# Moving sums of squares to GpSimd and reordering small products in a two-layer recurrent decoder trunk

## The edit

GpSimd adds the squares: tiles 1 to 7 one after the other into tile 0 for the norms ahead of the dense SwiGLU and of layer 1 (`add_squares`), and the two tiles of each head in layer 0; TensorE then multiplies one tile (one for each head) with ones (`head_col`). Layer 1's denominators are read on VectorE behind all eight samples and not after the third. The normaliser steps on TensorE stand in three places, and the samples' decay and scores behind the first state update. Layer 0's three score tiles use banks 3, 7, 3 and not bank 3 alone. Three products of constants go at the start, two are added ahead of the ranks of the router and two behind them.

```diff
--- before.py
+++ after.py
@@ -113,7 +113,7 @@
             use(l + f"kt{tt}", 4 + layer + tt)
         if layer == 0:
             for tt in range(TT):
-                use(l + f"sc{tt}", 3)
+                use(l + f"sc{tt}", (3, 7, 3)[tt])
         else:
             for hf in range(2):
                 use(f"L1sc0{hf}", 3 + hf)
@@ -412,6 +412,8 @@
         v_chain = sem("v_chain")
         a_chain = sem("a_chain")
         sq_ready = sem("sq_ready")
+        sq_added = sem("sq_added")
+        osq_added = sem("osq_added")
         inv_ready = sem("inv_ready")
         h_ready = sem("h_ready")
         rbc_ready = sem("rbc_ready")
@@ -792,8 +794,22 @@
                 gp.wait_ge(*copied(f"L0us{b}a"))
                 gp.wait_ge(*copied(f"L0us{b}b"))
                 gp.dma_start(S_s[0, b].rearrange("h k v -> k h v"), Ss[b]).then_inc(S_stored, 16)
+            for h in range(GH):
+                gp.wait_ge(osq_ready, h + 1)
+                gp.tensor_tensor(sq0[:, 2 * h, :], sq0[:, 2 * h, :], sq0[:, 2 * h + 1, :], ALU.add).then_inc(osq_added, 1)
+
+            def add_squares(i):
+
+                for kt in range(1, KT):
+                    gp.wait_ge(sq_ready, KT * i + kt + 1)
+                    n = (KT - 1) * (i - 1) + kt
+                    gp.tensor_tensor(hT[:, 0, :], hT[:, 0, :], hT[:, kt, :], ALU.add).then_inc(sq_added, 1)
+                    gp.wait_ge(sq_added, n)
+
+            add_squares(1)
             gp.wait_ge(S_stored, S_DONE)
             gp.wait_ge(prompt_S_stored, 16)
+            add_squares(2)
 
 
             def load_C(b):
@@ -930,7 +946,7 @@
 
             pe.wait_ge(const_ready, N_FIRST)
             bk = begin("x0")
-            for n in range(14):
+            for n in range(11):
                 pe.matmul(bk[:, 0:P], ones[:, :], ident[:, :], start=True, stop=True)
             pe.wait_ge(par_loaded, 16 * 5)
             bk = begin("par")
@@ -951,6 +967,13 @@
                 for tt in range(2):
                     pe.transpose(bk[:, tt:tt + 1], rbc[0:1, 1, tt * P:(tt + 1) * P], ident[0:1, 0:1])
                 end(pe.transpose(bk[0:STACK, 2:3], rbx[:, :], ident[0:1, 0:1]), name)
+
+            def norm_of_sum(i, name):
+
+                bk = begin(name)
+                pe.wait_ge(sq_added, (KT - 1) * i)
+                end(pe.matmul(bk[:, 0:T], ones[:, :], hT[:, 0, :], start=True, stop=True), name)
+                normed[0] = i // 2
 
             def norm(i, name):
 
@@ -1244,9 +1267,9 @@
 
             r_tile("L0", 4)
             bk = begin("L0ns")
-            for g in range(8):
-                pe.wait_ge(osq_ready, g // 2 + 1)
-                mm = pe.matmul(bk[0:MH, 0:T], head_col[:, g // 2, :], sq0[:, g, :], start=(g == 0), stop=(g == 7))
+            for h in range(GH):
+                pe.wait_ge(osq_added, h + 1)
+                mm = pe.matmul(bk[0:MH, 0:T], head_col[:, h, :], sq0[:, 2 * h, :], start=(h == 0), stop=(h == GH - 1))
             end(mm, "L0ns")
             r_tile("L0", 5)
             pe.wait_ge(f_ready, 1)
@@ -1273,7 +1296,7 @@
                                        kt == 0, kt == KT - 1)
                         end(mm, name)
                         if c == 0 and x == "g" and m == 0:
-                            norm(1, "Fss")
+                            norm_of_sum(1, "Fss")
                             normed[0] = None
             for c in range(D // COLS):
                 banks = [begin(f"Fw{2 * c + m}") for m in range(2)]
@@ -1293,7 +1316,7 @@
 
 
             qk_tile("L1", "q", 0)
-            norm(2, "L1ss")
+            norm_of_sum(2, "L1ss")
             for m in range(1, 4):
                 qk_tile("L1", "q", m)
             norm_tok(2, "L1rt")
@@ -1392,13 +1415,12 @@
             for tt in range(TT):
                 pe.wait_ge(*copied(f"L1kt{tt}"))
             begin("L1nu")
-            norm_steps((0, 1))
-            r_tile("L1", 1)
+            norm_steps((0,))
             scores(1, "0", 0, 4)
             scores(1, "1", 4, 4)
+            norm_steps((1,))
+            r_tile("L1", 1)
             end(norm_steps((2, 3)), "L1nu")
-            decay(2, "", 0, MH)
-            scores(2, "", 0, MH)
 
             den = psum[uses["L1den"][0]]
 
@@ -1417,6 +1439,8 @@
 
             values_ready("L1")
             update("L1", 0)
+            decay(2, "", 0, MH)
+            scores(2, "", 0, MH)
             r_tile("L1", 2)
             update("L1", 1)
             pe.wait_ge(*copied("L1sc00"))
@@ -1483,7 +1507,7 @@
                 for kt in token_after[m]:
                     token_tile(kt)
             bk = begin("Mga1")
-            for n in range(9):
+            for n in range(11):
                 pe.matmul(bk[:, 0:T], ones[:, :], going[:, :], start=True, stop=True)
             pe.wait_ge(chosen_ready, 1)
             bk = begin("Mrank")
@@ -1494,6 +1518,8 @@
                                chosen[:, s, :].unsqueeze(1).broadcast_to([P, n, NE]), start=False, stop=(s == TT - 1),
                                skip_group_check=True)
             end(mm, "Mrank")
+            for n in range(2):
+                pe.matmul(psum[uses["Mga1"][0]][:, 0:T], ones[:, :], going[:, :], start=True, stop=True)
 
             def gather(bank_of):
 
@@ -2498,11 +2524,10 @@
                 ve.wait_ge(C_scaled, b + 1)
                 for half, x in enumerate("ab"):
                     free(add_memory(Cs[b], take(f"L1us{b}{x}"), half), f"L1us{b}{x}")
-                if b == 2:
-                    free_step(ve.tensor_copy(rows[:, 8, :], take("L1den")[0:MH, 0:T]), "L1den")
-                    step(stt(rows[:, 9, :], rows[:, 8, :], -1.0, rows[:, 8, :], ALU.mult, ALU.max))
-                    step(ve.tensor_tensor(rows[:, 9, :], rows[:, 9, :], rows[:, 6, :], ALU.max))
-                    step(ve.reciprocal(rows[:, 9, :], rows[:, 9, :]))
+            free_step(ve.tensor_copy(rows[:, 8, :], take("L1den")[0:MH, 0:T]), "L1den")
+            step(stt(rows[:, 9, :], rows[:, 8, :], -1.0, rows[:, 8, :], ALU.mult, ALU.max))
+            step(ve.tensor_tensor(rows[:, 9, :], rows[:, 9, :], rows[:, 6, :], ALU.max))
+            step(ve.reciprocal(rows[:, 9, :], rows[:, 9, :]))
 
             def clear_rows(h):
 
```

## What the kernel has to compute

```python
def rms_norm(x, g):
    xf = x.astype(F32)
    y = xf * lax.rsqrt(jnp.mean(xf * xf, axis=-1, keepdims=True) + EPS)
    return (y * g.astype(F32)).astype(x.dtype)

def gla_mixer(x, S0, w_in, w_a2, b_a, g_norm, w_out):
    ...
    o, S_T = gla_recurrence(q, k, v, log_a.reshape(b, t, GLA_HEADS, GLA_DK), S0.astype(F32))
    o = rms_norm(o, g_norm).reshape(b, t, V_W).astype(x.dtype)
    y = (jax.nn.silu(r) * o) @ w_out

# mlstm_recurrence, one chunk
S = jnp.einsum('bhtd,bhsd->bhts', qi, ki) * jnp.exp(D - m_t[..., None])
num = w_inter[..., None] * jnp.einsum('bhtd,bhdv->bhtv', qi, C) + jnp.einsum('bhts,bhsv->bhtv', S, vi)
den = w_inter * jnp.einsum('bhtd,bhd->bht', qi, n) + jnp.sum(S, axis=-1)
h = num / jnp.maximum(jnp.abs(den), jnp.exp(-m_t))[..., None]
n_new = w_C[..., None] * n + jnp.sum(k_end, axis=2)

# trunk, layer i
h = rms_norm(x, norm_mix[i])
...
x = x + y
h = rms_norm(x, norm_ffn[i])
x = x + swiglu(h, ...)        # layer 1: moe_swiglu, a router and two of eight experts
```

## Baseline

| | |
|---|---|
| median of 3 runs | 1617.48 us (1615.91 to 1618.01) |
| profiled execution, its own time | 1618.63 us |
| span of the profile | 1616.8 us |
| TensorE (PE) busy | 1594.8 us, 99% of the span |
| VectorE (DVE), ScalarE (ACT), GpSimd (POOL) busy | 1213.9, 1003.2, 126.3 us |
| chain that ended last | PE 97%, DVE 1%, ACT 1% |

### One profiled run, no edit

How to read it: one execution, slowest core, us unless ns; L and a number is a source line. 1 busy time by engine, 2 the same in 40 slices (tenths; PEclk the granted TensorE clock), 3 DMA queues, 4 the chain that set the end, 5 groups by cost and what they waited for, 6 DMA issues and landing times.

```text
span 1616.8 us, 23231 instructions
## 1 busy us (share of the span) xinstructions
PE 1594.8 (99%) x8704; PEld 1248.6 (77%) x8704; DVE 1213.9 (75%) x1192; ACT 1003.2 (62%) x871; POOL 126.3 (8%) x173
## 2 busy tenths in 40 slices
PE   9999999999999899999999999999999999999997
PEld 7986999999998778677677677677677767777775
DVE  5634766654745565888888888888888988988888
ACT  5514543424432446777777777777778778778776
POOL 2011000000102223000000000000000000000010
PEclk9999999999998899999999999999999999999999
DMA  8545444445433355999999999999999999999993
GB/s 238 161 141 175 157 150 164 163 157 177 152 104 104 79 101 181 380 378 367 381 372 365 382 369 362 385 373 360 387 372 356 391 374 352 392 375 352 392 369 147
DMA packets 234521, 450.00 MB, mean 278 GB/s; under 512 B 16988, under 2 KB 83600, under 8 KB 234464
## 3 DMA queue, kind: packets, MB, share of 16 engines
q1 hardware_dynamic: 226208, 422.98, 73.0%
q0 software_dynamic: 7632, 24.54, 5.5%
q10 hardware_dynamic: 624, 1.70, 0.3%
HBM read 434.62 MB, written 14.57 MB: 278 GB/s over the span
## 4 chain that ended last, share of the span: by engine, by line
PE 97%; DVE 1%; ACT 1%; issue 0%; POOL 0%; DVEq 0%; POOLq 0%
PE bank L975 27%; PE bank L977 27%; PE bank L976 27%; PE bank L969 4%; PE bank L1571 1%; PE bank L1162 1%; PE bank L1230 1%; PE bank L960 1%; PE bank L1198 1%; PE bank L1185 1%; PE bank L1174 1%; PE bank L1505 0%; PE bank L1153 0%; PE bank L934 0%; PE bank L1455 0%
## 5 line engine op out<-in xcount | busy, mean ns | idle before, releaser
L2609 DVE TENSOR_TENSOR w_lo<-ring,w_hi 128x2048 fp32r<-128x2048 f32 x337 | 770.9, 2290 | 122.0 <-ACT w_hi L1935 120.0
L1935 ACT ACTIVATE w_hi<-ring 128x2048 fp32r<-128x2048 f32 x337 | 645.4, 1918 | 224.6 <-PE bank L977 224.5
L975 PE MATMUL bank<-w_hi,xg_hi 128*96 128x512 f32 x896 | 355.6, 397 | 0.9 <-DVE xg_lo L2619 0.9
L977 PE MATMUL bank<-w_hi,xg_lo 128*96 128x512 f32 x896 | 353.9, 395 | 0.0
L976 PE MATMUL bank<-w_lo,xg_hi 128*96 128x512 f32 x896 | 351.6, 392 | 0.0
L975 PE MATMUL bank<-work_split 128*128 128x288 f32 (+2 forms) x968 | 284.6, 294 | 0.0
L977 PE MATMUL bank<-work_split,ring_lo 128*128 128x288 f32 x776 | 228.4, 294 | 0.0
L976 PE MATMUL bank<-work_split 128*128 128x288 f32 x776 | 228.4, 294 | 0.0
L977 PEld LDWEIGHTS bank<-w_hi,xg_lo 128*96 128x96 f32 x896 | 144.4, 161 | 62.9
L975 PEld LDWEIGHTS bank<-w_hi,xg_hi 128*96 128x96 f32 x896 | 144.5, 161 | 61.4 <-DVE w_lo L2609 2.3
L976 PEld LDWEIGHTS bank<-w_lo,xg_hi 128*96 128x96 f32 x896 | 145.0, 162 | 60.0
(11 more groups left out here) (429 smaller groups left out, 1757.0 us busy)
## 6 DMA issues: line engine op xcount, KB each, us to landing
ring<-in_moe_w_gu_dram SPq DMA_DIRECT2D x225, 1024.0 KB, 6.1
ring<-in_moe_w_down_dram SPq DMA_DIRECT2D x112, 1024.0 KB, 6.0
ring<-in_ffn_w_gu_dram SPq DMA_DIRECT2D x22, 1024.0 KB, 5.1
ring<-in_gla_w_in_dram SPq DMA_DIRECT2D x12, 1024.0 KB, 9.1
ring<-in_mlstm_w_in_dram SPq DMA_DIRECT2D x12, 1024.0 KB, 5.2
ring<-in_ffn_w_down_dram SPq DMA_DIRECT2D x8, 1024.0 KB, 4.8
out_dram<-work POOLq DMA_DIRECT2D x9, 512.0 KB, 3.3
ring<-in_gla_w_out_dram SPq DMA_DIRECT2D x4, 1024.0 KB, 4.8
```

Of the source, the lines that this page charges most:

```text
L975: pe.matmul(out, w_hi_, x_hi, start=first, stop=False, skip_group_check=True)
L977: return pe.matmul(out, w_lo_, x_hi, start=False, stop=last, skip_group_check=True)
L1935: ac.activation(w_hi[:, j % SPLIT, :], src, ACT.Copy).then_inc(whi_ready, 1)
L2609: ve.tensor_tensor(w_lo[:, j % SPLIT, :], src, w_hi[:, j % SPLIT, :].bitcast(F32), ALU.subtract)\
```

## Expected

The prediction took TensorE to bound every stage touched; its terms, 7.5 + 4 + 3 + 1 + 0.7 = 16 us, were taken as 15 us for returning waits, giving 1602.5 us, range 1597 to 1609.

## Timing with the edit

Run time went down by 0.97%.

The kernel takes 1600.97 us after the change (median of 4 runs, 1599.52 to 1602.83), against 1616.7 us before (median of 4 runs): a ratio of 0.9903, with a 95% interval of 0.9885 to 0.9920. That is 15.7 us less (12.9 to 18.6). The profiled execution took 1600.69 us; its span is 1598.8 us, 18.0 us less than the span of the trace before.

A forecast was written before the change was run, and what follows sets the result against it.

The forecast's parts named there:

- TensorE bounds these stages, so products taken away count in full: In every stage touched, TensorE rarely idles, so work taken from its list counts in full unless a new wait replaces it.
- GpSimd's adds take 0.8 us and come 0.5 to 1.1 us late at each norm: At the norms, a GpSimd add of 288 columns takes about 0.8 us; TensorE waits about 0.5 to 1.1 us each.
- The feared case: VectorE holds up GpSimd's adds, both norms come late, TensorE's clock falls: about 1621 us; chance of slower 0.02.
- The sums give 7.5 us net: Squares summed on GpSimd for two norms and layer 0's head sums: net gain 5.5 + 2.0 us.
- Spreading the small products gives 4 us: Layer 1's one-column products slow neighbouring products by the low clock; splitting them and moving samples' decay and scores gains 4 us.
- Moving the denominators gives 3 us: Layer 1's denominators behind the samples: TensorE's 2.8 us wait for VectorE goes, 3 us with a little clock.
- Scores in two banks give 1.0 us: Layer 0's scores in two banks remove most of a 1.4 us wait of TensorE: 1.0 us.
- Three fewer opening products give 0.7 us: At the kernel's start, three fewer products of constants give about 0.7 us.
- The four products around the ranks give about nothing: Four products added before and after the router's ranks fill waits: about 0 us.

## Review

### Why the prediction came out right in total and not in its terms

The change took the kernel from 1616.7 to 1600.97 us, 15.7 us less; forecast were 15 us less, within 1597 to 1609 us. The main cause of the outcome is that TensorE, which has work for 99% of the span, had fewer products, waited less and ran less often at its low clock in several separate places, and that the expert loop behind them simply began earlier: it began 17.8 us earlier in the trace after, and the whole span is 18.0 us shorter. The largest single part is the move of layer 1's denominators. By itself it took the kernel from 1617.8 to 1611.0 us (6.8 us; interval 4.0 to 9.4). The sums on GpSimd alone gave 4.7 us (2.9 to 6.6), layer 0's second bank with the constant products 4.7 us (3.2 to 6.3), the spread of small products 2.1 us (0.5 to 3.7). The four ratios multiply to 0.9887 (18.2 us), and the whole change has 0.9903 with an interval of 0.9885 to 0.9920: the parts come to 2.5 us more than the whole, which its interval only just takes in.

How much of this is the clock can be estimated from the mean granted clock of every run: 0.9882 over 22 runs of the kernel before, 0.9925 over four of the kernel after. One minus the clock, times the span, is what the low clock cost: 19.0 us before and 12.0 us after, so by this estimate about 7 of the 15.7 us are clock and the rest is work and waits. For the parts it gives 4.9 us for the denominators, 3.4 us for the second bank with the constant products, 2.7 us for the spread and -1.0 us for the sums: the spread's gain is all clock, and that of the sums is all work.

Step by step:

- *TensorE bounds these stages, so products taken away count in full.* This held. A norm of eight products of 288 columns took 4.05 us and now takes one product. In the trace of the sums alone, the head sums gave 2.0 us, and the two norms 2.8 and 2.0 us behind GpSimd's waits.
- *GpSimd's adds take 0.8 us and come 0.5 to 1.1 us late at each norm.* Right for the add (median 0.81 us) and for the sum of the waits: TensorE waited 0.3 us at one norm and 1.2 us at the other, both just outside. The feared case, that VectorE holds up the adds and the kernel gets slower, touched single adds: one of the fourteen took 2.07 us, with the norm's last adds 9 us behind it.
- *The sums give 7.5 us net.* Mis-sized: with the sums alone 4.7 us were timed (2.9 to 6.6). At the edited products the trace has 6.8 us. The forecast left out a wait further on: TensorE comes to layer 1's values earlier and waits 0.8 us for VectorE, which reads a key tile late, behind the gates' steps (1.1 us lost in that stretch). A weight tile behind the decay products also lost 1.5 us to a low clock, in the traces of the sums alone and of the whole change. A third trace with the same sums has no such loss, so the sums alone don't bring it on.
- *Spreading the small products gives 4 us.* Too large, and only half right in mechanism; 2.1 us were timed (0.5 to 3.7), by the clock as forecast, but not where it was forecast. The forecast was that the run of one-column products brings the clock down, and that splitting it keeps the clock up. The trace shows the low clock again: the scores took 2.90 us where they had taken 1.95, and the r tile behind them 5.61 us (4.05 at full speed). Only the second low stretch went: the first update took 1.99 us and not 3.68 us. With no such product at all ahead of the scores, those scores still took 3.57 us, behind decay products of 8 rows and a wait of 0.87 us. So the one-column products were not the only cause; whether the decay products or the wait brought it on there is not shown.
- *Moving the denominators gives 3 us.* The place and the mechanism were right, the size too small: 6.8 us timed. The wait of 2.8 us went as forecast. The forecast allowed only a little for the clock. But behind the wait the loop's products ran slow (1.39, 1.23 and 1.84 us, where 1.09, 0.73 and 1.09 are usual), and in three of the five traces that have the wait so did the r tile behind the samples (5.84 against 4.15 us). From the first sample to the head sums the loop took 29.0 to 31.1 us in five traces with the denominators in it, and 24.7 to 26.2 us in three with them behind it.
- *Scores in two banks give 1.0 us.* Right in mechanism, and 1.7 us in the traces, as both waits went whole: from the first scores to the first update 6.1 us and not 7.9.
- *Three fewer opening products give 0.7 us.* Not shown. TensorE then stood 1.0 to 1.9 us until the parameters landed, which differs between executions (their first product began at 7.60, 8.14 and 8.46 us). In two of three traces with this edit the transposes behind that wait ran at about half speed (6.64 and 6.70 us against 4.41), and the start lost 1.7 and 2.0 us; in the third it gained 0.5 us, as much as the unchanged kernel did from one execution to the next. The Trainium skill's page "TensorE: Matmul & The Clock Gate" (Part 1) says that the throttled state is the default and that activity releases it. The granted clock agrees: 0.57 from 8 to 16 us behind the wait of 1.9 us, 1.00 behind one of 1.0 us.
- *The four products around the ranks give about nothing.* Mis-sized: the clock stays up behind them. In all three traces with them the gather takes 5.57 us; in all five without, it took 7.20 us behind a wait of 1.06 us. Which two of the four do it is not shown.

So the total was right because misses cancelled. By the timed parts the sums and the spread were 2.8 and 1.9 us too high, the denominators 3.8 us too low, and the second bank with the constants (1.7 us forecast, 4.7 us timed) 3.0 us too low. The size that was missed for the denominators and for the gather is one thing: these waits of TensorE cost their own length and then the low clock behind them. Of the 4.7 us timed for the second bank and the constants, 3.4 us is clock by the estimate above; 1.6 us of it is placed, in the gather, and the rest is not.

Some of the difference between traces belongs to no edit. An r tile ahead of layer 0's head sums took 5.84 us in both traces of the kernel before and 4.15 us in that of the whole change; with layer 1's small products alone moved, an edit that lies far behind it, it took 4.15 us as well. A tile of layer 0 ran at either clock in two traces of the unchanged kernel (1.6 us). What stays open is why the traces differ by 18.0 us where the runs differ by 15.7 us, beyond such steps, and what exactly brings the low clock on behind layer 1's decay products.

### What to carry to other kernels

Where TensorE bounds the kernel, an idle gap ahead of it can be worth more than its length: look in the trace whether the products behind it run slow, price the gap with them, at their slow and at their usual duration, and try to fill a gap that can't be removed with products whose results nobody reads. Here the waits of 2.8 us among the samples and of 1.06 us ahead of the gather had slow products behind them in all five traces that have them; the wait of 1.2 us for GpSimd had none in any of its three. Work of another engine that stands in a loop only because its input is ready there (here four VectorE steps, 3.3 us) belongs behind the loop, if its reader comes later. Before a part of a per cent is put down to an edit, take a second trace of the unchanged kernel, and time each part alone.

### What the runs showed of the hardware that was not expected

- Where a stretch was slow in one trace and not in another, its length differed by 1.5 to 1.7 us, at six places of the kernel. The granted clock is 0.53 in a stretch that is nearly all slow (494 to 500 us before the change) and 1.00 in one that isn't (495 to 498 us after it), and weight products start every 0.21 us or every 0.12 us; these are the levels of 1.2 and 2.4 GHz. The same program had one such stretch in one execution and not in the next.
- Eleven of GpSimd's 18 adds took 0.79 to 0.81 us, but the first add of a norm took 2.07 us. It began at 181.94 us, while a split of 2.29 us with two SBUF inputs ran on VectorE from 181.05 us. Less the usual 0.8 us it stood 1.3 us, about what was left of that split. The Trainium skill's page "SBUF — State Buffer" (section "SBUF: two separate sides") says that a VectorE instruction with two SBUF inputs and a GpSimd instruction that reads SBUF share a port pair as an exclusive lock, which whichever starts first holds to its end; this add's 2.07 us agrees. So do the other six adds of 0.90 to 1.18 us: each began while such an instruction ran on VectorE, and each was longer than 0.8 us by what was left of it, less 0.12 to 0.15 us. VectorE waits in its turn: instructions of 0.51 us that began during an add took 1.06 to 1.07 us.
